# Sliding-window attention units: scores and turned probabilities in 64x64 quarters of TensorE

**Trace summary.** How to read it: one execution, slowest core, us unless ns; L and a number is a source line. 1 busy time by engine, 2 the same in 40 slices (tenths; PEclk the granted TensorE clock), 3 DMA queues, 4 the chain that set the end, 5 groups by cost and what they waited for, 6 DMA issues and landing times.

```text
span 1311.6 us, 17234 instructions
## 1 busy us (share of the span) xinstructions
PE 1302.1 (99%) x6977; PEld 1102.4 (84%) x6977; DVE 925.1 (71%) x1192; ACT 641.2 (49%) x839; POOL 68.5 (5%) x148
## 2 busy tenths in 40 slices
PE   9999999999999999999999999999999999999997
PEld 8887788888888888887888888888888878888886
DVE  5798867766547666788876666776666888676665
ACT  7777645433344444457554344444443576543441
POOL 3221000000000000000300000000000003000000
PEclk9999999999999999999999999999999999999999
DMA  9644466555555555553655555565555444755550
GB/s 297 204 158 110 125 231 193 193 192 193 192 206 187 189 190 192 191 154 104 191 203 188 190 192 193 171 237 186 190 186 186 161 129 133 241 188 190 187 185 33
DMA packets 155312, 238.11 MB, mean 182 GB/s; under 512 B 4265, under 2 KB 110785, under 8 KB 155233
## 3 DMA queue, kind: packets, MB, share of 16 engines
q1 hardware_dynamic: 154576, 235.95, 54.3%
q0 software_dynamic: 384, 0.54, 0.3%
q10 hardware_dynamic: 272, 0.52, 0.1%
HBM read 235.95 MB, written 1.05 MB: 181 GB/s over the span
## 4 chain that ended last, share of the span: by engine, by line
issue 86%; PE 8%; POOL 2%; POOLq 1%; DVE 1%; ACT 1%; DVEq 1%; DMA 0%; SPq 0%
PE ps L1614 2%; PE ps L1615 2%; PE ps L1616 2%; POOL drs L574 1%; POOLq L573 1%; PE ps L1684 1%; POOL lrs L574 1%; DMA xres<-in_x_dram 0%; ACT ebuf L763 0%; PE ps L1809 0%; PE ps L1793 0%; PE ps L1745 0%; PE ps L1771 0%; DVEq L1102 0%; DVE ebuf L1100 0%
## 5 line engine op out<-in xcount | busy, mean ns | idle before, releaser
L543 DVE TENSOR_TENSOR wlo<-raw,whi 128x2048 fp32r<-128x2048 f32 x172 | 391.8, 2287 | 128.9 <-ACT whi L535 128.8
L535 ACT ACTIVATE whi<-raw 128x2048 fp32r<-128x2048 f32 x197 | 369.8, 1905 | 21.8 <-DMA raw<-in_w_up_dram 10.5
L2006 PE MATMUL ps<-xt_both,whi 128*128 128x512 f32 x1504 | 358.7, 390 | 0.0
L2006 PEld LDWEIGHTS ps<-xt_both,whi 128*128 128x128 f32 x1504 | 279.1, 188 | 55.9
L2011 PEld LDWEIGHTS ps<-xt_both,wlo 128*128 128x128 f32 x1504 | 193.4, 191 | 7.6
L1279 DVE TENSOR_REDUCE hid_a<-ps 128x512 f32<-128x1024 f32 (+1 forms) x98 | 115.3, 1177 | 119.2 <-PE ps L2011 119.0
L2011 PE MATMUL ps<-xt_both,wlo 128*128 128x256 f32 x1504 | 195.7, 283 | 0.0
L1614 PE MATMUL ps<-whi,ht_hi 128*128 128x512 f32 x480 | 187.7, 391 | 0.0
L1615 PE MATMUL ps<-wlo,ht_hi 128*128 128x512 f32 x480 | 187.3, 390 | 0.0
L1616 PE MATMUL ps<-whi,ht_lo 128*128 128x512 f32 x480 | 186.8, 389 | 0.0
L908 ACT ACTIVATE hid_b<-hid_a 128x512 f32<-128x512 f32 x40 | 25.2, 631 | 236.5 <-DVE hid_a L1279 236.5
(11 more groups left out here) (234 smaller groups left out, 1334.5 us busy)
## 6 DMA issues: line engine op xcount, KB each, us to landing
raw<-in_ffn_w_in_dram SPq DMA_DIRECT2D x80, 1024.0 KB
raw<-in_ffn_w_out_dram SPq DMA_DIRECT2D x44, 1024.0 KB
raw<-in_w_in_dram SPq DMA_DIRECT2D x36, 1024.0 KB
raw<-in_w_up_dram SPq DMA_DIRECT2D x16, 1024.0 KB
raw<-in_w_down_dram SPq DMA_DIRECT2D x16, 1024.0 KB
raw<-in_w_out_dram SPq DMA_DIRECT2D x8, 1024.0 KB
raw<-in_ffn_w_in_dram SPq DMA_DIRECT2D x16, 512.0 KB
raw<-in_w_out_dram SPq DMA_DIRECT2D x8, 512.0 KB
```

The source lines that it names most:

```text
L535: act.activation(whi[j][:, :], raw[j][:, :], ACT.Copy).then_inc(hi_done, 1)
L543: dve.tensor_tensor(wlo[j][:, :], raw[j][:, :], whi[j][:, :].bitcast(F32), ALU.subtract).then_inc(lo_done, 1)
L2006: pe.matmul(o(k).rearrange("p (j n) -> p j n", j=2), whi[w][:, block(b, k)], xt_both[:, :, b, :], start=b == 0, stop=False)
```

**Old kernel.**

| what | before |
|---|---|
| time, median of 3 (lowest to highest) | 1312.9 us (1312.8 to 1312.98) |
| profiled execution: its time, its span | 1313.38 us, 1311.6 us |
| TensorE busy | 1302.1 us, 99% |
| weight loads busy | 1102.4 us, 84% |
| VectorE, ScalarE busy | 925.1 us (71%), 641.2 us (49%) |
| granted TensorE clock, mean | 0.999 |

**Reference program.**

```python
s = jnp.einsum('bnqhgd,bnkhd->bnhgqk', qb, kb).astype(jnp.float32) * scale
s = jnp.where(mask[None, :, None, None, :, :], s, -jnp.inf)
m = jnp.maximum(jnp.max(s, axis=-1, keepdims=True), sk)
e = jnp.exp(s - m)
p = e / (jnp.sum(e, axis=-1, keepdims=True) + jnp.exp(sk - m))
o = jnp.einsum('bnhgqk,bnkhd->bnqhgd', p.astype(v.dtype), vb)
```

**Patch.** A sliding unit's score product of 64x128 weights becomes two products of 64x64 weights, for the halves of its queries. A transpose of 128x128 becomes four fp32 products with a 64x64 identity, one for each quarter; quarters from the two halves of the tokens on the rows go to two PSUM banks (5 and 6), and two units share the pair of banks, side by side in the columns. The semaphore for turned probabilities rises once for two units; ScalarE copies each unit out of both banks, both units in the same step. The waits follow the new places.

```diff
-PT_READS = {2: (0,), 3: (1,), 4: (2,), 5: (3,), 6: (4, 5), 8: (6, 7)}
+PT_READS = {2: (0, 1), 4: (2, 3), 6: (4, 5), 8: (6, 7)}
...
         def turned2(f):
-            if f < HALF // 2:
-                return ps[:, 5 + f % 2, :]
-            return ps[:, 6 - f % 2, :] if f < HALF else ps[:, 6, :]
+            if f < HALF:
+                c = f % 2 * TOK
+                return ps[:, 5:7, c:c + TOK].rearrange("p h (j n) -> p h j n", n=HD)
+            return ps[:, 6, :]
...
         def layer_read_pt(act, l, f):
             if f < HALF:
-                act.wait_ge(pt_ready, UNITS * (l + 1) + f + 1)
-                act.activation(ptb2[f % 2][:, :], turned2(f), ACT.Copy).then_inc(pt_out, 1)
+                act.wait_ge(pt_ready, UNITS * (l + 1) + f - f % 2 + 2)
+                act.activation(ptb2[f % 2][:, :].rearrange("p (j h n) -> p h j n", h=2, n=HD), turned2(f),
+                               ACT.Copy).then_inc(pt_out, 1)
...
             if what == "dq":
                 pe.wait_ge(qk_out, QK1_BANKS + QK2_BANKS * l + 3)
-                pe.wait_ge(pt_out, UNITS * (l + 1) + 1)
+                pe.wait_ge(pt_out, UNITS * (l + 1) + 2)
...
+            if f < HALF:
+                for c in range(2):
+                    for r in range(KV):
+                        rows, cols = slice(r * HD, (r + 1) * HD), slice(c * HD, (c + 1) * HD)
+                        m = pe.matmul(layer_set(f)[cols, r, :], qkt2[rows, q, t * P + c * HD:t * P + (c + 1) * HD],
+                                      qkt2[rows, k, :], start=True, stop=True)
+                m.then_inc(s_ready, 1)
+                return
             for r in range(KV):
...
         def layer_turn_probs(pe, l, f):
             pe.wait_ge(a_ready, UNITS * l + f + 1)
-            if f == 1:
+            if f == 0:
                 pe.wait_ge(v_read, 4 * l + 1)
-            elif f >= 2:
-                pe.wait_ge(pt_out, UNITS * (l + 1) + (f if f == HALF // 2 else f - 1))
+            elif f % 2 == 0:
+                pe.wait_ge(pt_out, UNITS * (l + 1) + f)
             if f == 2:
                 pe.wait_ge(qk_out, QK1_BANKS + QK2_BANKS * l + 5)
-            if f == 7:
+            if f == 6:
                 pe.wait_ge(qk_out, QK1_BANKS + QK2_BANKS * l + 7)
             for r in range(KV):
                 for k in range(TT):
-                    c = (r * TT + k) * P
-                    m = pe.transpose(turned2(f)[:, c:c + P], ebuf2[f % 3][:, r, k * P:(k + 1) * P], ident[:, :])
-            m.then_inc(pt_ready, 1)
+                    for c in range(2):
+                        for h in range(2):
+                            rows, cols = slice(h * HD, (h + 1) * HD), slice(c * HD, (c + 1) * HD)
+                            m = pe.matmul(turned2(f)[cols, h, r * TT + k, :],
+                                          ebuf2[f % 3][rows, r, k * P + c * HD:k * P + (c + 1) * HD],
+                                          ident[rows, rows], start=True, stop=True)
+            if f % 2 == 1:
+                m.then_inc(pt_ready, 2)
```

**Predicted.** TensorE, busy 99% of the span, was taken to bound the kernel. Scores unchanged and turnings 0.75 us more in each of eight pairs gave +6 us, hence 1319.0 us, between 1311.5 and 1325.0.

**Outcome.** The kernel needs nearly the same time, 0.14% more.

| what | after |
|---|---|
| time, median | 1316.09 us, beside 1313.19 us for the kernel before in the same sessions |
| ratio to before | 1.0014, 95% interval 1.0008 to 1.0021: 1.1 to 2.8 us slower |
| profiled execution: its time, its span | 1316.6 us, 1314.8 us |
| TensorE busy | 1304.7 us, 99%, in 7489 matmul records (6977 before) |
| weight loads busy | 1104.2 us, 84% |

The span grew by 3.2 us between the two profiled executions. Only half of that belongs to the change: the first input tile landed later in the profile after, and its weight strips began at 21.61 us instead of 20.07. Executions of both kernels fall on two such levels some 2 us apart (medians 1312.93 and 1314.88 us before, 1314.61 and 1316.60 after), and the change costs 1.7 us on either; one execution after, of 2472.46 us at a granted clock of 0.854, is left out of the ratio.

A forecast was written before the change was run, and what follows sets the result against it.

The forecast's parts named there:

- TensorE bounds the stretch, and reading two units together stays hidden: Sliding units' steps: TensorE, busy 99% of the span, bounds; reading pairs delays a read under a microsecond, hidden.
- Scores stay about the same: Sliding scores: four quarters stream as many columns as two halves, twice the instructions, about the same 1.07 us a pair.
- The two quarters of one row half load their weights one after the other: Turnings: two quarters of a row half probably share a load port, so 1.6 us a pair, 0.75 more than before.
- +6 us: Turnings: 0.75 us more a pair, over eight pairs, four in each of two layers.
- The price of 50 ns: Turnings' weight loads: 64 columns cost about 50 ns, from loads of 186 ns (128 columns) and 136 (64).
- Returning to the full array: Pairs that follow outputs: going from quarters back to the full array may cost 0.1 to 0.2 us more each.
- If all four quarters run side by side and scores and turnings follow without a drain: Scores and turnings: without the 0.2 us drain after scores, eight pairs save up to 1.6 us; kernel 1311.3 us.
- faster by over 0.2%: Whole kernel: outcome of a time more than 0.2% below the kernel before; chance 0.12.

**Why the prediction had the direction right and the size wrong.**

The forecast was 1319.0 us, 6 us more than before; the measured change is 1.1 to 2.8 us. The main cause: turning the probabilities in quarters takes TensorE 1.04 to 1.10 us for a pair of units where eight transposes took 0.85, and TensorE, busy 99% of the span, has nothing to hide it behind. A layer's stretch is here the time from the first scores of the sliding units to the first scores of the other units. With the quarter turnings alone (scores in halves) it grew from 33.92 to 35.04 us and the kernel was 1.0026 (1.0015 to 1.0037) times as long; with the scores alone in quarters the stretch was 33.77 us. Together they make 34.72 us, 0.8 us more in each of two layers. The measured ratio is 1.0014 (1.0008 to 1.0021).

1. *TensorE bounds the stretch, and reading two units together stays hidden.* Right. ScalarE's wait for what it copies next grew from 1.23 to 1.53 us in the second step, and no TensorE group of the stretch waited for a copy.

2. *Scores stay about the same.* Nearly: 1.07 us became 1.02 to 1.03 in most steps and 0.92 where turnings in quarters stood right behind, about 0.3 us less in a layer. The streaming is the same (in the trace, records in quarters start four at a time and those in halves two at a time, each time some 0.21 us apart); what is saved is turn-over to the next group.

3. *The two quarters of one row half load their weights one after the other, at 50 ns each, so a pair needs 64 x 50 / 2 = 1.6 us.* This step failed, and with it the size: 0.75 us more for a pair was forecast, 0.19 to 0.25 was measured, and +6 us became about +1.6. A set of 64 loads and products that was issued a second time took 0.94 us more, so the loads cannot have needed 1.6. Single weight loads show why: four begin within 0.02 us of each other, each lasts some 135 ns, and the next four follow 0.06 us later, where two files at 50 ns would put 0.10 us between. The products keep the same pace: 0.94 us for 64 records (a product is two) is 59 ns for every four, and 64 columns at the transposes' 106 ns for 128 would be 53 ns, so all four quarters must work side by side. That the loads share nothing is argued from these starts.

   The price of 50 ns, the difference between loads of 128 columns (186 ns) and of 64 (136), was not tested by itself: the transposes' loads, 128 columns too, lasted 141 ns, and loads of 29 ns in two files would also fit the 0.94 us (64 x 29 / 2), though not the 0.02 us. No row that the prediction used shows a limit between the two column halves: the outputs, with 16 loads of 64 columns on the two halves of the columns in 1.02 us, fit both readings (16 x 50 ns in single file is 0.8 us).

The Trainium skill, "TensorE: Matmul & The Clock Gate", Part 3 (The mechanism), says that a load overlaps products in flight only where the group of rows differs; "TensorEngine Tiling (Array Packing)", Key Properties, says that different tiles load and multiply in parallel. The 0.94 us and the four loads within 0.02 us go with the second.

4. *Returning to the full array may cost 0.1 to 0.2 us more in each pair that follows outputs.* The size was right, though no row stood behind it and the +6 us left it out; but every pair pays it, also the one that follows scores in quarters. A set of quarter turnings takes 0.94 us in itself. With quarters ahead of it and the full array behind it takes 1.04, with outputs (two halves of the columns) ahead and quarters behind 0.98, with another division of the array on both sides 1.09. That makes about 0.05 us for coming in, 0.10 for going out, 0.15 for both, and the strip pieces behind a pair take 0.03 to 0.05 us more as well. Transposes on the full array pay none of it at their end: eight take 0.85 us.

The Trainium skill, "TensorEngine Tiling (Array Packing)", Key Properties, says that a change of the tiling mode drains TensorE where a change of the tile alone does not. These runs agree, in that a group of quarters took 0.05 to 0.15 us more where the division of the array changed beside it.

5. *If all four quarters run side by side and scores and turnings follow without a drain, the kernel is 1.6 us faster.* The first half of that came true and the second only in one step of four: in two others the outputs, in another arrangement, stand between scores and turnings, and the last step has no sliding scores. Where the turnings were put ahead of the scores, so that quarters followed quarters in the three steps that have both, the stretch fell from 34.72 to 34.37 us, still above the 33.92 of halves and transposes. The prediction's sum for this case gave 1311.3 us, which lies below the stated range (from 1311.5 us), and nothing in the prediction reaches the "faster by over 0.2%" (under 1310.3 us) that had a chance of 0.12.

Of the 0.24 us that turnings behind outputs cost more, 0.15 is thus the change of arrangement and 0.09 the set itself (0.94 against 0.85). What holds the set at 14.7 ns a record (0.94 / 64), where perfect sharing at the transposes' speed would be 13.3 (0.85 / 64), was not tried and stays open.

**What to carry to other kernels.**

Cutting full-array fp32 transposes into quarters shortened nothing here (0.94 us for 0.85), and each group paid 0.05 to 0.15 us more for entering and leaving another division of the array. Before such a change, list the groups in the order in which TensorE meets them with their shapes, and count where the shape changes. An overlap that would decide the sum should be taken from a group in which it is the limit, or bounded from both sides.

**What the runs showed of the hardware that was not expected.**

Four quarters of TensorE load weights and multiply fp32 side by side: 64 loads of 135 ns and their products took 0.94 us, some eight loads in flight at a time.

With 128 such records in a group, TensorE paused twice inside a group of turnings, for 0.98 and 1.2 us, and twice for 0.3 us in other groups nearby, without any wait that the profile shows. No group of 64 in the traces paused. Each of the four pauses ended 1.3 to 1.5 us after a packet of 16 KB on the instruction queue had landed (one landed at 595.51 us, and TensorE went on at 597.00); other such packets came without a pause, and whether TensorE waited for its instructions is not shown. With its pauses that kernel's stretch took 40.2 and 40.4 us in the two layers, 1.7 and 1.9 us more than 34.72 and four further sets of 0.94 make. The cause stays open.
